# First convolution's input of a two-block layer: four chunks computed with hi and lo activations side by side, and a logarithm's series moved by four slots

## The diff under test

For the first four chunks of `xbc` (`XBC_JOINED`) each weight block of the high part is multiplied with hi and lo activations in one matmul of 512 columns (`stream_wide`, as for the second q chunk), and the low part with the hi activations in one of 256. A tile of 128 features then fills a bank, its two halves side by side: columns 0 to 255 and 256 to 511, to be added. A chunk holds four banks instead of two. ScalarE copies the first halves to `conv_in` and the second ones to `xbc_low` (space of `zg_half[0]`); GpSimd adds them in place. The centre tap of such a chunk is made in the next slot, behind the split of a weight piece. The two parts of the logarithm's series go from slots 11 and 12 to slots 15 and 16, and `ndt_wide` gets a wait for `ndt_ready`.

```diff
--- before.py
+++ after.py
@@ -114,6 +114,7 @@
 
 TURN_AT = {18: 0, 19: 1, 20: 2, 21: 3, 22: 4, 24: 5}
 WIDE_Q = (4, 5, 2, 3)
+XBC_JOINED = 4
 SILU_AT = {19: (2, 3), 21: (4,), 23: (5,), 25: (6,)}
 TAPS_AT = {9: 0, 13: 1, 15: 2, 17: 3, 19: 4, 21: 5, 23: 6, 25: 7}
 LAST_TAPS = 26
@@ -338,6 +339,7 @@
         conv_tap0, conv_tapped, conv_silu, z_first_silu = (
             sem("conv_tap0"), sem("conv_tapped"), sem("conv_silu"), sem("z_first_silu"))
         z_last_silu, skip_ready = sem("z_last_silu"), sem("skip_ready")
+        xbc_joined = sem("xbc_joined")
         conv_scaled, gated2 = sem("conv_scaled"), sem("gated2")
         later_lows = sem("later_lows")
         cum_ready = sem("cum_ready")
@@ -363,6 +365,10 @@
 
 
         uses, fills, where = [0] * 8, [0] * 8, {}
+        xbc_low = zg_half[0][:, :, 512:1024].rearrange("p r (a t) -> p r a t", a=2)
+
+        def xbc_bank(c, i):
+            return i if c == 0 else (i + 2) % 4
 
         def ready(eng, key):
 
@@ -651,8 +657,8 @@
                 if form == "wide" and chunk:
                     stream_wide(s, lambda i: 4 * (chunk % 2) + i, 2 if closes else 4)
                     return
-                if name in joined_later:
-                    stream_wide(s, lambda i: (WIDE_Q if name == "q" else range(4))[i], 2, between)
+                if name in joined_later or name == "xbc" and chunk < XBC_JOINED:
+                    stream_wide(s, lambda i: WIDE_Q[i] if name == "q" else xbc_bank(chunk, i), 2, between)
                     if name == "q" and closes:
                         pair[0] ^= 1
                     return
@@ -1244,6 +1250,12 @@
                                    ACT.Copy).then_inc(ff_hi_ready, 1)
 
 
+            def middle_tap(c):
+                for i in range(4):
+                    f = 4 * c + i
+                    act.activation(acc_of(c)[:, i, :], conv_in[c % 2][:, i, PAD:PAD + TOK], ACT.Identity,
+                                   scale=conv_w[:, 2, f:f + 1], bias=conv_b[:, f:f + 1]).then_inc(conv_tap0, 1)
+
             act.preload_act_table(ACT.Sqrt)
             act.wait_ge(x_landed[0], 16)
             act.activation(x[:, 0, 0:512], x_first[:, 0, 0:512], ACT.Square,
@@ -1289,6 +1301,9 @@
                         ready(act, ("decay", g - 2, 1, 1))
                     act.activation(cum_s[g % 2][:, :, :], cum[:, :, :], ACT.Identity, scale=quad[:, 10 + g:11 + g],
                                    bias=quad[:, 18 + g:19 + g]).then_inc(cum_s_ready, 1)
+                if s and slots[s - 1][0] == "xbc" and slots[s - 1][5] and slots[s - 1][2] < XBC_JOINED:
+                    act.wait_ge(xbc_joined, 2 * slots[s - 1][2] + 2)
+                    middle_tap(slots[s - 1][2])
                 name, form, chunk, part, opens, closes = slots[s]
                 if s == 0:
                     ready(act, "rel")
@@ -1349,18 +1364,25 @@
                         act.wait_ge(conv_tapped, 4 * (c - 1))
                     if c in (4, 5):
                         ready(act, ("turn", c - 4, 1))
-                    for half in range(2):
+                    for half in range(2) if c < XBC_JOINED else ():
+                        ready(act, ("xbc", c, 2 * half)), ready(act, ("xbc", c, 2 * half + 1))
+                        b = xbc_bank(c, 2 * half)
+                        act.activation(conv_in[k][:, 2 * half:2 * half + 2, PAD:PAD + TOK], ps[:, b:b + 2, 0:TOK],
+                                       ACT.Copy)
+                        if c:
+                            act.wait_ge(xbc_joined, 2 * c - 1 + half)
+                        for i in range(2 * half, 2 * half + 2):
+                            act.activation(xbc_low[:, i // 2, i % 2, :], ps[:, xbc_bank(c, i), TOK:2 * TOK],
+                                           ACT.Copy).then_inc(*drain_of(("xbc", c, i)))
+                    for half in range(2) if c >= XBC_JOINED else ():
                         key = ("xbc", c, half)
                         ready(act, key)
                         act.activation(conv_in[k][:, 2 * half:2 * half + 2, PAD:PAD + TOK],
                                        ps[:, bank(key), :].rearrange("p (a b) -> p a b", a=2),
                                        ACT.Copy).then_inc(*drain_of(key))
-                    for i in range(4):
-                        if i % 2 == 0:
-                            emptied(act, ("xbc", c, i // 2))
-                        f = 4 * c + i
-                        act.activation(acc_of(c)[:, i, :], conv_in[k][:, i, PAD:PAD + TOK], ACT.Identity,
-                                       scale=conv_w[:, 2, f:f + 1], bias=conv_b[:, f:f + 1]).then_inc(conv_tap0, 1)
+                    if c >= XBC_JOINED:
+                        emptied(act, ("xbc", c, 0)), emptied(act, ("xbc", c, 1))
+                        middle_tap(c)
                 if 0 <= s - 9 < 8:
                     prob_out("a1", s - 9, 0, prob_t1)
                     prob_out("a1", s - 9, 1, prob_t1)
@@ -2022,9 +2044,9 @@
                     log_exponent()
                 if s == 8:
                     log_ratio()
-                if s == 11:
+                if s == 15:
                     log_series(range(LOG1P_TERMS, LOG1P_TERMS // 2, -1))
-                if s == 12:
+                if s == 16:
                     log_series(range(LOG1P_TERMS // 2, 0, -1))
                     minus_log()
                 if s == 10:
@@ -2038,6 +2060,7 @@
                     dve.tensor_copy(adt_wide[:, :, :, :], adt[:, :, :].rearrange("p c (d h) -> p (c d) h", d=2)
                                     .unsqueeze(2).to_broadcast([P, 4, 4, HEADS]))
                     dve.memset(ndt_wide[:, :, 0:2, :], 0.0)
+                    dve.wait_ge(ndt_ready, 1)
                     dve.tensor_copy(ndt_wide[:, :, 2:4, :], ndt[:, :, :].rearrange("p c (d h) -> p (c d) h", d=2)
                                     .unsqueeze(2).to_broadcast([P, 4, 2, HEADS])).then_inc(adt_wide_ready, 1)
                 if s == 18:
@@ -2213,6 +2236,12 @@
                                                    ap=[[1, P], [REL_W, Q_HEADS], [1, BIAS_W]])
                            ).then_inc(bias1_landed, 16)
 
+            for c in range(XBC_JOINED):
+                for half in range(2):
+                    emptied(pool, ("xbc", c, 2 * half)), emptied(pool, ("xbc", c, 2 * half + 1))
+                    v = conv_in[c % 2][:, 2 * half:2 * half + 2, PAD:PAD + TOK]
+                    pool.tensor_tensor(v, v, xbc_low[:, half, :, :], ALU.add).then_inc(xbc_joined, 1)
+
             def state_inputs(g):
 
                 if g:
```

## The computation

```python
h = rmsnorm(x, pre_mix_norm[l])
proj = h @ w_in[l]
z, xbc, dt_raw, q, k, v, gates = split_cols(proj, IN_SPLITS)      # xbc: 4096 columns
...
xbc = jax.nn.silu(depthwise_conv(xbc, conv_w, conv_b))            # 5 taps along the tokens
xs, bs, cs = split_cols(xbc, (D_INNER, G * N, G * N))
dt = jax.nn.softplus(dt_raw + dt_bias)
a = -jnp.exp(a_log)
y_fwd = ssd_scan(xs, dt[:, :, 0], a[0], bs, cs)                   # decays are exp(segsum(dt * a))
y_bwd = fl(ssd_scan(fl(xs), fl(dt[:, :, 1]), a[1], fl(bs), fl(cs)))
...
y_attn = window_attention(q, k, v, sink, rel_table) @ w_attn_out[l]
...
x = x + rmsnorm(mixed, post_mix_norm[l])
f = jnp.square(jax.nn.relu(h @ w_mlp_in[l])) @ w_mlp_out[l]
x = x + rmsnorm(f, post_mlp_norm[l])
# a second block of the same kind (neighbourhood attention, gated convolution, MLP) follows
```

## Where the time went without the edit

| what | value |
|---|---|
| time, median of 3 | 928.25 us |
| profiled execution: its time, its span | 928.36 us, 926.6 us |
| PE busy | 920.4 us, 99% |
| DVE busy | 661.1 us, 71% |
| ACT busy | 531.1 us, 57% |
| POOL busy | 59.5 us, 6% |
| granted TensorE clock | 1.000 |
| chain that ended last | PE 95%, DVE 3% |
| DVE busy in the third to tenth of 40 slices, tenths | 7 9 9 8 9 8 7 8 |
| ACT conv_in copy (L1355), idle before it for PE, 45 to 160 us | 6 times, 10.5 us |
| POOL x_state product (L2221), 128x256, mean | 1734 ns |

### Profiler output for the unedited kernel

The page is one execution under the profiler, slowest core; times in us unless marked ns, Lnnn a source line. Parts: engine busy times, 40 slices in busy tenths (PEclk is TensorE's granted clock), DMA queues, the critical chain, the costliest instruction groups (busy, mean ns, idle before and its releaser), DMA issues.

```text
span 926.6 us, 12892 instructions
## 1 busy us (share of the span) xinstructions
PE 920.4 (99%) x5136; PEld 791.5 (85%) x5136; DVE 661.1 (71%) x970; ACT 531.1 (57%) x753; POOL 59.5 (6%) x59
## 2 busy tenths in 40 slices
PE   9999999999999999999999999999999999999998
PEld 7988999988888888888888888888888898888886
DVE  6679989878888655788775556767865768876333
ACT  7457787697874733665554335767654356554330
POOL 1000001013331000000004300000000000000000
PEclk9999999999999999999999999999999999999999
DMA  8943334452226475555557854544356445455541
GB/s 308 371 150 125 102 127 162 166 196 92 91 95 247 171 285 179 182 181 184 191 197 218 238 204 179 182 182 137 126 197 214 166 140 202 182 187 222 187 175 46
DMA packets 25277, 166.49 MB, mean 180 GB/s; under 512 B 2987, under 2 KB 3115, under 8 KB 6913
## 3 DMA queue, kind: packets, MB, share of 16 engines
q1 hardware_dynamic: 22464, 156.12, 47.1%
q0 software_dynamic: 2752, 9.54, 3.3%
HBM read 164.57 MB, written 1.08 MB: 179 GB/s over the span
## 4 chain that ended last, share of the span: by engine, by line
PE 95%; DVE 3%; DMA 0%; ACT 0%; issue 0%; SPq 0%; DVEq 0%; ACTq 0%
PE ps L406 57%; PE ps L591 14%; PE ps L596 7%; PE ps L522 2%; PE ps L883 1%; PE ps L812 1%; PE ps L827 1%; PE ps L903 1%; PE ps L929 1%; PE ps L676 1%; PE ps L529 1%; PE ps L892 1%; PE ps L837 1%; DVE conv_acc L1810 1%; DVE gates L1949 1%; DVE gates L1946 1%
## 5 line engine op out<-in xcount | busy, mean ns | idle before, releaser
L1551 DVE TENSOR_TENSOR w_lo<-raw,w_hi 128x2048 fp32r<-128x2048 f32 (+1 forms) x144 | 332.8, 2316 | 177.0 <-ACT w_hi L1117 177.0
L1117 ACT ACTIVATE w_hi<-raw 128x2048 fp32r<-128x2048 f32 (+1 forms) x144 | 274.0, 1906 | 180.7 <-PE ps L406 150.4
L406 PE MATMUL ps<-w_hi,ht 128*128 128x512 f32 (+1 forms) x576 | 183.2, 390 | 0.0
L591 PE MATMUL ps<-ht,w_hi 128*128 128x512 f32 x576 | 142.5, 393 | 0.0
L406 PEld LDWEIGHTS ps<-w_hi,ht 128*128 128x128 f32 x576 | 107.6, 188 | 22.2 <-issue 1.0
L591 PEld LDWEIGHTS ps<-ht,w_hi 128*128 128x128 f32 x576 | 104.4, 188 | 20.9 <-issue 1.5
L406 PE MATMUL ps<-w_lo,ht 128*128 128x512 f32 (+1 forms) x288 | 111.0, 385 | 0.0
L406 PE MATMUL ps<-ht,w_hi 128*128 128x256 f32 x544 | 100.9, 286 | 0.0
L406 PE MATMUL ps<-w_hi,ff_hi 128*128 128x512 f32 x256 | 99.7, 389 | 0.0
L406 PE MATMUL ps<-w_lo,ff_hi 128*128 128x512 f32 x256 | 99.6, 389 | 0.0
L406 PE MATMUL ps<-w_hi,ff_lo 128*128 128x512 f32 x256 | 99.6, 389 | 0.0
(11 more groups left out here) (311 smaller groups left out, 1209.6 us busy)
## 6 DMA issues: line engine op xcount, KB each, us to landing
raw<-in_w_stream SPq DMA_DIRECT2D x143, 1024.0 KB, 4.8
bias<-rel_scratch POOLq DMA_DIRECT2D x1, 3072.0 KB, 21.8
bias<-in_rpb POOLq DMA_DIRECT2D x16, 128.0 KB, 8.7
raw<-in_w_kv SPq DMA_DIRECT2D x2, 864.0 KB, 8.6
x_first<-in_x_in SPq DMA_DIRECT2D x2, 512.0 KB, 4.0
raw<-in_w_stream SPq DMA_DIRECT2D x2, 512.0 KB, 6.3
gates<-in_gate_bias POOLq DMA_DIRECT2D x4, 256.0 KB, 5.8
gates<-in_gate_bias POOLq DMA_DIRECT2D x2, 512.0 KB, 9.3
```

Of the source, the lines that this page charges most:

```text
L406: ins = pe.matmul(o, still, moving, start=first and n == 0, stop=last and n == 2, skip_group_check=True)
L591: pe.matmul(ps[:, bank_of(i), :], hi[:, cols(kt, i)], ht[:, :, 4 * part + kt, :], start=opens and kt == 0, stop=False, skip_group_check=True)
L1117: act.activation(split_home(s)[0][:, 0:width(s)], raw[s % RAW_RING][:, 0:width(s)], ACT.Copy).then_inc(hi_ready, 1)
L1551: dve.tensor_tensor(lo[:, 0:width(s)], raw[s % RAW_RING][:, 0:width(s)], hi[:, 0:width(s)].bitcast(F32), ALU.subtract).then_inc(lo_ready, 1)
```

## On the chip

New time over old: 1.0025, so close to no change.

The changed kernel takes 930.83 us (median of 8 runs, 930.45 to 931.14); the kernel before took 928.27 us beside it (8 runs). That is 2.56 us more, 0.28% by the medians; the ratio on record is 1.0025, with a 95% interval of 1.0016 to 1.0033. The prediction was 928.0 us, with a range up to 929.5, so the time lies outside it. The profiled execution took 930.45 us with a span of 928.6 us, against 928.36 and 926.6 before: it shows 2.1 of the 2.56 us. The granted TensorE clock is 1.000 in both.

What follows compares the result with a forecast made beforehand. TensorE, busy 99% of the span with 95% of the chain, was taken to set the end; its 1.4 us saving would be handed back as waits for VectorE's moved series, giving 928.0 us, range 926.7 to 929.5.

Steps and rivals of the forecast that it cites:

- TensorE would save about 1.4 us: TensorE's joined matmuls: a slot's 5.76 us become 5.58, eight slots times 0.18 us; no more than about 1.5 us.
- banks would be given back in time by ScalarE: Banks of the joined chunks: given back barely in time, without a visible wait.
- its copies and the later centre tap would cost nothing: ScalarE: sixteen 256-wide copies, some 0.3 us each; centre tap one slot later, but VectorE takes those tiles later still.
- the moved series would meet 2.07 us of slack at the cumulative sums: VectorE, second table: done at 134.0, read by TensorE at 136.08; the series shifts it 3.05 us later.
- hand the saving back: TensorE: the 1.4 us return as waits at the cumulative sums and the bank of the attention values just before.
- near 136.2: Second table of the cumulative sums: ready near 136.2 us, just where TensorE stood before.
- 0.9 us for an earlier start: VectorE's unbroken stretch from 104.33 us: starts some 0.9 us earlier because TensorE is ahead.
- the strongest way to the slower side: GpSimd's additions slow VectorE's unbroken stretch, a bank comes free late, each 1 us or more: 930.3 us; slower 0.19.
- 3.4 us each: GpSimd: eight additions at perhaps 3.4 us, as the 256-wide product there takes 1.73.

## Afterwards

### Why the prediction was wrong

The main cause of the loss is VectorE, which between 104 and 138 us goes from one operation to the next without waiting for another engine, and was given 4.6 us more work there. At the end of this stretch stands `ndt_wide`, the table that TensorE's first matmul of the cumulative sums reads; before the change it was ready 2.07 us ahead of that matmul, and this is the slack. Two loads share it: the series of the logarithm (3.05 us), moved into the stretch, and the time lost beside GpSimd's additions (1.55 us). TensorE then waits 1.28 us for a bank that VectorE empties late and 1.21 us for the table, and gives back more than the joined matmuls save. With the series put back alone the kernel took 927.65 us, 0.93 us less than before the change; with the series moved and nothing joined 929.98 us, 1.40 more; with both and the additions cut to 8 of 256 columns 928.98 us, 0.40 more; with both whole it is 2.56 us more.

Point by point:

- That TensorE would save about 1.4 us by running fewer matmuls over the same columns was nearly right. A slot, the stretch of one weight piece with its part of the attention, got shorter by 0.17 us (8.92 to 8.75) where 0.18 was foreseen; over the seven and a half slots from the first attention scores on this is an estimate of 1.3 us. With the series in its old place and the additions cut, 1.02 us of it reached the end, the rest going mostly into a longer wait at the bank that the transposes of slot 15 need.
- That banks would be given back in time by ScalarE, and that its copies and the later centre tap would cost nothing, was right: TensorE waits for none of them in the changed kernel, though a copy took 0.38 us and not 0.3. Its waits are two for VectorE's `ot_lo`, the low part of the attention values, which empties the bank (1.9 us in all), and one for `ndt_wide` (1.2 us).
- That the moved series would meet 2.07 us of slack at the cumulative sums and hand the saving back was right as a mechanism. With nothing joined, the kernel with the moved series took 1.40 us more.
- The step that failed is the time at which VectorE's second table would be ready: "near 136.2" in the prediction. It was ready at 138.17 (137.94 + 0.23). The sum had 3.05 us for the series less 0.9 us for an earlier start. Added to 134.01, where the table was ready before, that is 136.16. Two terms were mis-sized. VectorE starts the stretch at 103.72 instead of 104.33, 0.6 us earlier, not 0.9. And the time that VectorE loses beside GpSimd was left at nothing in the likeliest case: it is 0.78 us in the series (three terms 1.72 us instead of 0.94) and 0.77 us in the weight split (3.05 instead of 2.28). 134.01 + 3.05 - 0.6 + 1.55 gives 138.0. Another 0.15 us is a small operation of the softmax, which took 0.32 us instead of 0.17 beside an addition of the third chunk (at 114.79).
- The contention had been named as the strongest way to the slower side, with 930.3 us. It was the outcome, at 930.83. The additions themselves were guessed at 3.4 us each, far too long: the median is 1.10 us, and they hurt in spite of that.

TensorE's account from the first scores to the sums closes nearly: 0.47 us more at the bank of slot 15 (the second four transposes follow after 1.25 us instead of 0.78), 1.44 us at the bank of slot 16 (1.88 instead of 0.44), 1.36 us between the last attention values and the sums (5.35 instead of 3.99), less 1.28 us of saving, is +1.99. Measured is +2.12 (89.04 us instead of 86.92).

Why the two parts together cost 2.1 us more than the sum of what each cost alone (1.5 us by the traces): slack is spent once. With the chunks joined and the series in its old place, VectorE is 1.41 us slower beside the additions, and the table is still ready 0.44 us before it is read. Cutting the additions then gains 0.09 us, which is within the noise. With the series moved nothing is left of the slack, and the same cut gains 1.85 us (928.98 against 930.83, from two comparisons; 1.64 us between the starts of the sums in the two traces). Without the additions the parts do add up: 1.02 us gained by joining and 1.40 lost by the series make +0.38, and both together took 0.40 us more. So the excess belongs to the additions, met by a stretch with no slack left.

That the kernel with the moved series and nothing joined lost 1.40 us rather than the 1.0 to 1.3 expected, its trace explains, though no run has this alone. Its centre taps wait for both copies of a chunk, which makes ScalarE's copies of the probabilities 0.2 us late. TensorE has two short waits for them, 0.4 us together, that the traces of the other kernels don't have, and half of that comes back in slot 15. That leaves about 1.2 us for the series, and with it the sum of the two parts without the additions is +0.2 us instead of +0.38, still within the noise of the +0.40 measured.

### What to carry to other kernels

When work is moved on an engine that isn't the bottleneck, look for its next idle gap and for who reads what it makes before that gap: the slack at that reader is the budget, and every other load that the same change puts on the stretch (here what a neighbouring engine's operations cost it) comes out of the same budget. Price the parts of a change together there, not one by one. A load that costs nothing measurable alone, as the additions here, can cost all of its time once another part has used up the slack. Then the part that is worth a gain alone is kept without the other: here the joined chunks without the moved series.

### What the runs showed of the hardware

- GpSimd's additions of two tiles in SBUF (128x512) took 1.10 us where VectorE was idle, read PSUM or came second; VectorE's softmax operations, one operand in PSUM, kept their 0.48 us beside them. VectorE's operations with both tensors in SBUF were held up: 0.78 us in the series terms, 0.77 us in a split. GpSimd was held up as well, the two additions of the third chunk taking 3.93 us together beside a split (from 111.14). The Trainium skill, "SBUF — State Buffer", section "Who interferes with whom", says that a VectorE instruction with two SBUF inputs contends with a GpSimd instruction that reads SBUF, and that the later of the two waits until the first is done. The trace agrees: the addition that began at 129.17 us kept 1.09 us, and the split that began behind it at 129.36 took 3.05, 0.77 more, where 0.90 us of the addition were left; the one that began at 126.41, in the middle of VectorE's taps, took 1.77.
- An addition of GpSimd over 128x16 instead of 128x512 took 0.22 us where VectorE was idle or read PSUM, and 0.72 us in the mean of the eight of the kernel that has both parts and the cut additions. The difference is waiting: the one that began at 129.06, in the middle of a split of VectorE, ended at 130.84, just behind the split. So a GpSimd duration in such a profile can be mostly a wait for VectorE. At that length the additions left VectorE's 0.94 and 2.28 us as they were. GpSimd's rows, and VectorE's split:

```profile
93.71 0.22 POOL L2244 TENSOR_TENSOR conv_in<-conv_in,zg 128x16 f32<-128x16 f32 x1 [31.82 <-ACT zg L1375]
...
129.06 1.78 POOL L2244 TENSOR_TENSOR conv_in<-conv_in,zg 128x16 f32<-128x16 f32 x1 [1.86 <-ACT zg L1375]
```

```profile
128.49 2.28 DVE L1573 TENSOR_TENSOR w_lo<-raw,w_hi 128x2048 fp32r<-128x2048 f32 x1
```

- For TensorE, 256-column matmuls follow each other at 0.12 us, and sixteen joined ones (eight of 512 and eight of 256 columns) take 2.79 us, where twenty-four of 256 take 2.88: the same columns, eight matmuls fewer, 0.09 us less.
